# Last stage by VectorE alone, a ring of six tiles, and eight residual tiles kept in SBUF

### Which function is being tuned?

```python
def _rms(x, g):
    xf = x.astype(F32)
    y = xf * lax.rsqrt(jnp.mean(xf * xf, axis=-1, keepdims=True) + EPS)
    return (y * g.astype(F32)).astype(x.dtype)

def _hier_moe(h, w_grp, b_grp, w_exp, b_exp, w1, w3, w2):
    ...
    gate = jnp.sum(jax.nn.one_hot(e_id, N_EXPERTS, dtype=F32) * w_top[..., None], axis=1).astype(h.dtype)
    out = jnp.zeros_like(t)
    for e in range(N_EXPERTS):
        y = (jax.nn.silu(t @ w1[e]) * (t @ w3[e])) @ w2[e]
        out = out + gate[:, e:e + 1] * y
    return out.reshape(B, L, D)

def reference(x, c, ctx, ...):
    ...
    x = x + ga_a * (jnp.concatenate([na_out, hg_out], axis=-1) @ w_out[l])
    h = _rms(x, norm_ffn[l]) * (1.0 + sc_f) + sh_f
    x = x + ga_f * _hier_moe(h, w_grp[l], b_grp[l], w_exp[l], b_exp[l], w1[l], w3[l], w2[l])
    return _rms(x, norm_final)
```

### Which lines change?

The gate's product moves from GpSimd to VectorE, directly behind the sum, and the residual sum follows in the same iteration; the normalization comes one iteration later, no longer three. ScalarE's square follows one tile later, no longer two. The ring has six slots of yab and xt, no longer five. The last eight tiles' residuals stay in xres: they are neither stored in the second sequence's p4 nor loaded again. To keep xres free, the experts' weight buffers and the ring are placed around it, partly where hT was, which is no longer used by then.

```diff
--- before.py
+++ after.py
@@ -22,7 +22,7 @@
 OUTSIDE = -3.0e4
 NBLK = 79
 NSTR = 3
-NF = 5
+NF = 6
 C_IOTA, C_FIRST, C_P, C_ORD = 0, 128, 132, 133
 NDC = C_ORD + NBLK
 SB_BASE = 16512
@@ -199,6 +199,7 @@
             return PS[i // 2][:, (i % 2) * 512:(i % 2) * 512 + 512]
 
         G = Arena(nc, "g", SB_BASE)
+        hT_at = G.at
         hT = G.take("hT", [128, 8, SEQ], BF16)
         hcT = G.take("hcT", [128, 8, LC], BF16)
         ident32 = G.take("ident32", [128, 128], F32)
@@ -287,6 +288,7 @@
 
         A = Arena(nc, "p4", mix_end)
         xres = A.take("xres", [128, 8, D], F32)
+        xres_end = A.at
         garep = A.take("garep", [128, D], F32)
         Arep = A.take("Arep", [128, D], F32)
         shrep = A.take("shrep", [128, D], F32)
@@ -300,8 +302,13 @@
         hst = [A.take("hst%d" % i, [128, D], BF16) for i in range(3)]
 
         A = Arena(nc, "moe", base)
-        W13 = [A.take("W13_%d" % i, [128, 8192], BF16) for i in range(NSTR)]
-        W2 = [A.take("W2_%d" % i, [128, 4096], BF16) for i in range(NSTR)]
+        W13 = [A.take("W13_%d" % i, [128, 8192], BF16) for i in range(2)]
+        assert A.at <= mix_end
+        A = Arena(nc, "moe", xres_end)
+        W13 += [A.take("W13_2", [128, 8192], BF16)]
+        A2 = Arena(nc, "moe2", hT_at)
+        W2 = [A2.take("W2_%d" % i, [128, 4096], BF16) for i in range(NSTR)]
+        assert A2.at <= hT_at + 2 * 8 * SEQ
         hblk = [A.take("hblk%d" % i, [128, D], BF16) for i in range(4)]
         hTb = [A.take("hTb%d" % i, [128, 8, 128], BF16) for i in range(2)]
         sa = [A.take("sa%d" % i, [128, 512], F32) for i in range(2)]
@@ -341,7 +348,10 @@
         moe_end = A.at
 
         A = Arena(nc, "fin", base)
-        yab = [A.take("yab%d" % i, [128, 2, D], F32) for i in range(NF)]
+        yab = [A.take("yab%d" % i, [128, 2, D], F32) for i in range(4)]
+        assert A.at <= mix_end
+        A = Arena(nc, "fin", xres_end)
+        yab += [A.take("yab%d" % i, [128, 2, D], F32) for i in range(4, NF)]
         xt = [A.take("xt%d" % i, [128, D], F32) for i in range(NF)]
         nfrep = A.take("nfrep", [128, D], F32)
         ost = [A.take("ost%d" % i, [128, D], F32) for i in range(3)]
@@ -1362,7 +1372,8 @@
             for i in range(NT + 4):
                 if i < NT:
                     sp.wait_ge(*when(DVE, "x1", b, 2 * i + 1))
-                    sp.e.dma_start(out=x1_d[b * SEQ + i * 128:b * SEQ + (i + 1) * 128, :], in_=xres[:, i % 8, :]).then_inc(*done(X1S[i % 8], b, i))
+                    if b < NB - 1 or i < NT - 8:
+                        sp.e.dma_start(out=x1_d[b * SEQ + i * 128:b * SEQ + (i + 1) * 128, :], in_=xres[:, i % 8, :]).then_inc(*done(X1S[i % 8], b, i))
                 t = i - 4
                 if 0 <= t and t + 8 < NT:
                     x_load(t + 8)
@@ -1508,7 +1519,8 @@
                     lg_add(i // 4 - 2)
             lg_add(3)
             for i in range(NT - 8, NT):
-                dve.wait_ge(*when(X1S[i % 8], b, i))
+                if b < NB - 1:
+                    dve.wait_ge(*when(X1S[i % 8], b, i))
             for t in range(NT - 3, NT):
                 dve.wait_ge(*when(HS[t % 3], b, t))
             e.memset(tmp[0][:, 0:1], 0.0).then_inc(*done(DVE, "p4end", b))
@@ -1829,12 +1841,17 @@
             V.here(DVE, "end", "moe")
 
 
+        def held_x(i):
+
+            return xres[:, i % 8, :] if i >= NTT - 8 else xt[i % NF][:]
+
         def fin_load(sp, i):
             if i >= NF:
                 sp.wait_ge(*when(DVE, "ost", i - NF))
             y2 = y_d.rearrange("(k r) d -> r k d", k=2)
             sp.e.dma_start(out=yab[i % NF][:], in_=y2[i * 128:(i + 1) * 128, :, :]).then_inc(*done(YL[i % NF], i))
-            sp.e.dma_start(out=xt[i % NF][:], in_=x1_d[i * 128:(i + 1) * 128, :]).then_inc(*done(X1L[i % NF], i))
+            if i < NTT - 8:
+                sp.e.dma_start(out=xt[i % NF][:], in_=x1_d[i * 128:(i + 1) * 128, :]).then_inc(*done(X1L[i % NF], i))
 
         def fin_sp(sp):
             enter(sp, "moe")
@@ -1852,10 +1869,7 @@
                 sp.wait_ge(*when(OUT[(NTT - 3 + i) % 3], NTT - 3 + i))
 
         def fin_pool(pool):
-            for i in range(NTT):
-                ya, yb = yab[i % NF][:, 0, :], yab[i % NF][:, 1, :]
-                pool.wait_ge(*when(DVE, "ysum", i))
-                pool.e.tensor_tensor(yb, yb, garep2[i // NT][:], ALU.mult).then_inc(*done(POOL, "yga", i))
+            pass
 
         def fin_act(act):
             for i in range(NTT + 2):
@@ -1863,28 +1877,29 @@
                     ya = yab[i % NF][:, 0, :]
                     act.wait_ge(*when(YL[i % NF], i))
                     act.e.activation(ya, ya, AF.Copy, scale=g12[:, i, 0:1]).then_inc(*done(ACT, "y1", i))
-                t = i - 2
-                if t >= 0:
+                t = i - 1
+                if 0 <= t < NTT:
                     act.wait_ge(*when(DVE, "x2", t))
                     if t:
                         act.wait_ge(*when(ACT, "finsq", t - 1))
-                    act.e.activation(junk5[:], xt[t % NF][:], AF.Square, accum_out=ssq[:, t:t + 1]).then_inc(*done(ACT, "finsq", t))
+                    act.e.activation(junk5[:], held_x(t), AF.Square, accum_out=ssq[:, t:t + 1]).then_inc(*done(ACT, "finsq", t))
                     act.wait_ge(*when(ACT, "finsq", t))
                     act.e.activation(rstd[:, t:t + 1], ssq[:, t:t + 1], AF.Sqrt, bias=epsb[:], scale=1.0 / D).then_inc(*done(ACT, "finsqrt", t))
 
         def fin_dve(dve):
             e = dve.e
-            for i in range(NTT + 3):
+            for i in range(NTT + 1):
                 if i < NTT:
                     ya, yb = yab[i % NF][:, 0, :], yab[i % NF][:, 1, :]
                     dve.wait_ge(*when(ACT, "y1", i))
                     e.scalar_tensor_tensor(yb, yb, g12[:, i, 1:2], ya, ALU.mult, ALU.add).then_inc(*done(DVE, "ysum", i))
+                    dve.wait_ge(*when(DVE, "ysum", i))
+                    e.tensor_tensor(yb, yb, garep2[i // NT][:], ALU.mult).then_inc(*done(DVE, "yga", i))
+                    if i < NTT - 8:
+                        dve.wait_ge(*when(X1L[i % NF], i))
+                    dve.wait_ge(*when(DVE, "yga", i))
+                    e.tensor_tensor(held_x(i), held_x(i), yb, ALU.add).then_inc(*done(DVE, "x2", i))
                 t = i - 1
-                if 0 <= t < NTT:
-                    dve.wait_ge(*when(POOL, "yga", t))
-                    dve.wait_ge(*when(X1L[t % NF], t))
-                    e.tensor_tensor(xt[t % NF][:], xt[t % NF][:], yab[t % NF][:, 1, :], ALU.add).then_inc(*done(DVE, "x2", t))
-                t = i - 3
                 if t >= 0:
                     dve.wait_ge(*when(NFIN, "all"))
                     dve.wait_ge(*when(ACT, "finsqrt", t))
@@ -1892,7 +1907,7 @@
                     dve.wait_ge(*when(DVE, "finrec", t))
                     if t >= 3:
                         dve.wait_ge(*when(OUT[t % 3], t - 3))
-                    e.scalar_tensor_tensor(ost[t % 3][:], xt[t % NF][:], rstd[:, t:t + 1], nfrep[:], ALU.mult, ALU.mult).then_inc(*done(DVE, "ost", t))
+                    e.scalar_tensor_tensor(ost[t % 3][:], held_x(t), rstd[:, t:t + 1], nfrep[:], ALU.mult, ALU.mult).then_inc(*done(DVE, "ost", t))
 
         def fin_pe(pe):
             pass
```

### Where does the old version spend its time?

One profiled execution on the slowest core, in us unless ns is written; L12 is line 12 of the kernel. 1 busy time (PEld: TensorE's weight loads), 2 busy tenths in 40 slices (PEclk: granted clock), 3 DMA queues, 4 the chain that ended last, 5 costly groups with the idle time before them and its releaser, 6 DMA issues.

```text
span 2759.4 us, 33942 instructions; the slowest of 8 cores (2700.1 to 2759.4 us)
## 1 busy us (share of the span) xinstructions
PE 2006.5 (73%) x11101; PEld 1095.6 (40%) x11101; DVE 1352.1 (49%) x2362; ACT 1204.4 (44%) x2007; POOL 848.2 (31%) x678
## 2 busy tenths in 40 slices
PE   7977988886584895988878675594688898993000
PEld 7975433333343545433333343442344344441000
DVE  0014355537758674255545757687422222223777
ACT  0016365657866337155666867341122222222333
POOL 0000121114333140111204333132455555553443
PEclk9999999888796898999979887697799999997555
DMA  4454165742214357155681212453446564545887
GB/s 160 152 145 157 31 126 116 149 49 43 43 27 66 136 170 224 29 114 102 134 108 27 43 31 43 119 175 127 151 140 213 178 229 149 200 144 178 283 288 262
DMA packets 94012, 362.96 MB, mean 132 GB/s; under 512 B 30347, under 2 KB 30987, under 8 KB 79760
## 3 DMA queue, kind: packets, MB, share of 16 engines
q0 software_dynamic: 50720, 179.51, 28.0%
q1 hardware_dynamic: 43120, 181.28, 19.5%
HBM read 559.73 MB, written 133.69 MB: 251 GB/s over the span
## 4 chain that ended last, share of the span: by engine, by line
PE 55%; DVE 13%; ACT 13%; issue 9%; DMA 7%; another core or an unknown queue 1%; SPq 1%; DVEq 0%; POOL 0%; ACTq 0%; POOLq 0%
PE ps L1751 8%; PE ps L675 8%; PE ps L402 6%; PE ps L1758 6%; DMA yab<-ypair 4%; PE ps L1395 4%; PE ps L953 3%; PE ps L716 3%; PE ps L943 3%; PE ps L697 2%; PE ps L1420 2%; PE ps L649 2%; DVE ost L1895 2%; DVE P L814 2%; DVE lf L1177 1%
## 5 line engine op out<-in xcount | busy, mean ns | idle before, releaser
L1751 PE MATMUL ps<-W,hTb 128*128 128x512 bf16 x1264 | 307.3, 384 | 18.8 <-DVE hTb L1812 17.4
L675 PE MATMUL ps<-hT,wqk 128*128 128x512 bf16 x1024 | 242.4, 392 | 10.2 <-ACT hcT L466 6.7
L814 DVE SCALAR_TENSOR_TENSOR P<-ps,bias 128x256 f32<-128x256 f32 (+4 forms) x384 | 199.5, 570 | 83.4 <-PE ps L697 69.8
L1711 POOL DMA_INDIRECT W<-wbf,wid_u x158 | 159.1, 1007 | 216.3 <-PE ps L1751 144.3
L757 ACT ACTIVATE Pt<-P 128x768 bf16<-128x768 f32 (+2 forms) x192 | 163.7, 873 | 115.0 <-DVE P L814 113.4
L1801 ACT ACTIVATE yst<-ps 128x512 f32<-128x512 f32 x158 | 94.4, 597 | 261.6 <-PE ps L1758 184.1
L943 PE MATMUL ps<-hT,wq 128*128 128x512 bf16 x768 | 193.7, 412 | 14.3 <-ACT sig L1056 8.0
L1751 PEld LDWEIGHTS ps<-W,hTb 128*128 128x128 bf16 x1264 | 119.9, 99 | 158.7 <-issue 37.4
L1758 PE MATMUL ps<-W,uTb 128*128 128x512 bf16 x632 | 165.6, 385 | 14.4 <-DVE uTb L1820 7.7
L402 PE MATMUL ps<-scT,wst 128*128 128x3 f32 x768 | 164.0, 353 | 16.2 <-DMA wst<-w_mod 16.2
L402 PEld LDWEIGHTS ps<-scT,wst 128*128 128x128 f32 x768 | 163.9, 333 | 16.2 <-issue 16.2
(11 more groups left out here) (273 smaller groups left out, 4025.2 us busy)
## 6 DMA issues: line engine op xcount, KB each, us to landing
wbf<-w POOLq DMA_DIRECT2D x48, 1024.0 KB, 9.0
yab<-ypair SPq DMA_DIRECT2D x32, 1024.0 KB, 7.4
wst<-w_mod SPq DMA_DIRECT2D x12, 2048.0 KB, 8.2
bias<-biasg SPq DMA_DIRECT2D x16, 1408.0 KB, 12.9
xst<-x SPq DMA_DIRECT2D x32, 512.0 KB, 4.5
xres<-x SPq DMA_DIRECT2D x32, 512.0 KB, 5.5
x<-xres SPq DMA_DIRECT2D x32, 512.0 KB, 3.0
xt<-x SPq DMA_DIRECT2D x32, 512.0 KB, 8.3
```

What stands on the lines that cost most here:

```text
L675: i = pe.e.matmul(bank(6 + x), wqk[w][:, k, x * 128:(x + 1) * 128], hT[:, k, tsl], start=k == 0, stop=k == 7)
L814: i = e.scalar_tensor_tensor(dst, src, 0.125, bi, ALU.mult, ALU.add)
L1711: pool.e.indirect_dma_start(out=dst[n % NSTR][:], out_offset=None, in_=src, in_offset=bass.IndirectOffsetOnAxis(ap=wid_u[:, n:n + 1], axis ...
L1751: i = pe.e.matmul(bank(b_ + n % 2), hTb[n % 2][:, k, :], W13[n % NSTR][:, base_ + k * 512:base_ + (k + 1) * 512], start=k == 0, stop=k == 7)
```

### How fast was the old version?

| what | value |
|---|---|
| time, median of 3 runs | 2776.52 us (2744.64 to 2803.89) |
| profiled execution: time, span of its slowest core | 2760.89 us, 2759.4 us |
| spans of the eight cores | 2700.1 to 2759.4 us |
| VectorE, ScalarE, GpSimd, TensorE busy | 1352.1, 1204.4, 848.2, 2006.5 us |
| the gate's product on GpSimd, 32 times | 101.1 us, mean 3161 ns |
| yab loads, xt loads, issue to landing (median) | 7.4 us, 8.3 us |
| GB/s in the last three slices of 69 us | 283, 288, 262 |
| the chain of waits: DMA yab<-ypair | 4% of the span |

### What happened to the run time?

Faster: a run takes 1.0% less time than it did.

The change takes 0.9899 of the time before, 95% interval 0.9853 to 0.9946: of 2776.5 us some 28 us (15 to 41 us by the interval), which makes 2748 us. The forecast was 2731 us, 45 us less, with a range of 2702 to 2763. The medians of all 22 executions of each kernel, 2785.5 us with the change and 2780.0 us without, show no gain, since in many executions, most of those with the change among them, one die (cores 0 to 3, or 4 to 7) ends late or at a lower clock; the ratio leaves those out.

A forecast was written before the change was run, and what follows sets the result against it. The prediction took the last stage to be bound by a loop with too few loads in flight. 24 x 5.9 + 8 x 5.5 = 186 us plus about 9 is 195 against 240: 45 off 2776.5 gives 2731 us, range 2702 to 2763.

The forecast's parts named there:

- The old stage is bound by a loop: Last stage, 32 output tiles: with only one or two of five slots in flight, a loop sets 7.5 us per tile.
- The final product falls from 2.88 to 1.28 us: VectorE's final product per output tile: 2.88 us on average before, 1.28 us once GpSimd had finished.
- the 5.5 us of the forecast: VectorE's four passes per output tile with small gaps: about 5.5 us, said to bind the last eight tiles.
- 24 tiles at 5.9 us each, 142 us, by a rate of 355 GB/s: Last stage, 24 tiles: transfers of 2.1 MB per tile at 355 GB/s set 5.9 us each.
- fill and drain: Start and end of the last stage: about 9 us on top of the tiles' 186 us.
- 240 us as the stage before: Last stage before the change, from about 2519 us to the end at 2759.4 us: 240 us, 7.5 us per tile.
- The strongest way to the other side: Last stage: more loads only queue longer at 285 GB/s; only 4.2 MB left out counts, 15 us, about 2761 us.
- Stores left out and moved weight buffers lie off the path: The eight stores left out of the projection's stage and the moved weight buffers were said to lie off the path.
- a stage that VectorE alone sets: Opposite chance, last stage: transfers reach about 390 GB/s and VectorE's 186 us sets the stage; 2722 us.

### Why was the prediction right in direction and mechanism, and too high in its saving?

The main cause of the measured 1.0% is that more loads are in flight in the last stage. The stage takes 207 to 209 us in place of 234.5 us in the mean of the eight cores, 25 to 27 us, and the kernel 28 us less (0.9899 of 2776.5 us). Of this some 18 us come with the loads in flight, and 7 to 9 us with the eight residuals that are no longer loaded. The forecast was 45 us.

- *The old stage is bound by a loop: a slot of the ring is loaded again so late that too few loads are in flight.* Right. A ring of eight slots in the old kernel, with GpSimd's product and the old order kept, brought the stage from 234.5 to 217.0 us, and core 3's transfers from 285 to 322 GB/s. The last stage's part of the change (VectorE alone, the shorter order, six slots), with all residuals stored and loaded, gave 216.4 us, which is no more. So VectorE in place of GpSimd showed no gain beyond that of a deeper ring. The shorter order and the engine swap were not tried one by one.
- *The final product falls from 2.88 to 1.28 us.* Right: 1285 ns after. It did not count as long as the transfers set the pace. In the last eight tiles VectorE does set it, and takes 5.4 us per tile, against the 5.5 us of the forecast.
- *24 tiles at 5.9 us each, 142 us, by a rate of 355 GB/s.* This term was mis-sized. The bytes of these tiles, 50.3 MB, took core 5 of the changed kernel the 163 us from 2527 to 2690 us (23 us at 284 GB/s and 140 us at 313 GB/s with the DMA engines 0.99 busy), which is 6.8 us per tile, and 21 us more than forecast. The rest of its stage, 52 us, is what the forecast had for the last eight tiles and for fill and drain, 8 x 5.5 + 9 = 53 us; together that is the 214.7 us of this core, where 195 us were forecast. The 355 GB/s had been read from 23 us of core 3, in which the first loads stood together. The same opening window moved 284 GB/s on core 5 of the changed kernel and 267 GB/s on core 3 with the ring of eight: it was no measure of the rate that the stage can hold. What made it high can be read beside it: core 2 moved only 255 GB/s in those 23 us, whereas core 4 moved 328 GB/s beside the 284 of core 5, so that the two neighbours together had 610 and 612 GB/s.
- *240 us as the stage before.* Too high by about 6 us for a typical core. Core 3, the one that the page shows, had the longest last stage of the eight, 242.7 us; the mean was 234.5 us and the second die (cores 4 to 7) had 229.0 to 232.8 us. A forecast of 195 us from 240 us gave 45 us; 209.3 from 234.5 us is 25 us.
- *The strongest way to the other side: 285 GB/s is what each core gets when all eight load.* It did not come. In the kernel before, the eight cores moved 286 to 308 GB/s each from 2569 to 2680 us, core 3 the least of them; with the ring of eight they moved 303 to 334 GB/s from 2541 to 2680 us. Had the rate stayed, only the 15 us for the bytes left out would have remained. Leaving the eight residuals in place alone, with the old loop, shortened the stage by 3.4 us (231.1 us); on top of the loads in flight it was worth 7 to 9 us (216.4 us against 209.3 us on another chip, and 207.2 us). That fits bytes that count only where the transfers are the limit.
- *Stores left out and moved weight buffers lie off the path.* Right. With these alone the expert stage took 520 to 557 us on the first die and 508 to 519 us on the second, as with the buffers in their old places; and the span of cores 4 to 7 was 2707.7 us, against 2708.5 us before.

That the transfers bound the changed stage is shown from both sides. Without the 24 residual loads, 12.6 of 62.9 MB, it fell to 187.8 us, where VectorE was busy 143.5 of 155 us; the forecast had named 186 us for a stage that VectorE alone sets. With six store tiles in place of three, and all bytes kept, it stayed at 203.6 us and 0.98 busy, although the waits for stores had gone.

What holds the full engines at 313 to 328 GB/s is shared by two neighbouring cores; this can be read from the rows of the other cores in the trace of the change that took 2743.5 us. From 2600 to 2640 us cores 4, 5, 6 and 7 moved 321, 318, 333 and 318 GB/s, all 0.98 to 1.00 busy. From 2680 to 2690 us cores 0 to 3 were done or nearly done, and cores 4, 5, 6 and 7, in this order, show:

```profile
2680.00:2690.00 10.00, 0.00 (x0) 0.00 (x0) 9.24 (x11) 4.97 (x8) 0.00 (x0) 0.50 0.99 335
2680.00:2690.00 10.00, 0.00 (x0) 0.00 (x0) 7.57 (x8) 2.59 (x4) 0.00 (x0) 0.50 1.00 310
2680.00:2690.00 10.00, 0.00 (x0) 0.00 (x0) 1.45 (x2) 0.08 (x1) 0.00 (x0) 0.61 0.26 105
2680.00:2690.00 10.00, 0.00 (x0) 0.00 (x0) 8.54 (x10) 4.69 (x6) 0.00 (x0) 0.50 1.02 413
```

Core 7, whose neighbour core 6 was nearly done, rose to 413 GB/s with its engines as busy as before. Cores 4 and 5, both still loading, stayed at 335 and 310 GB/s, although all eight cores together had fallen from 2590 to 1268 GB/s. Cores 5 and 7 had the same kinds of transfers then, five loads of yab and five stores each from 2660 to 2690 us. So the limit is neither the engines of one core nor a sum over all eight: two neighbours that both load have some 640 to 650 GB/s together, and a busy share of 0.99 does not say that the engines are at their own peak. What it is that the two share is not shown.

Left open: why the expert stage is longer on some cores, by 12 us and more, up to some 130 us (627 us against 495 to 501). On one chip cores 0 to 3 had it, before as with the last stage, the placement or the ring changed alone; on another, cores 5 and 7, in the kernel before as with the change; on a third, with the change's own buffers and six store tiles, cores 0 to 3 again (526 to 566 us against 508 to 517). Which cores have it goes with the chip and not with the change; whether the change makes it longer there was not measured. Since the slowest core sets the time it can hide a gain of 17 us: the ring of eight alone was no faster by the slowest core (1.0106, interval 0.9989 to 1.0222) but 17 us shorter on the four cores with the even expert stage.

### What carries over to other kernels?

Count how many loads are really in flight, which is the ring's slots less the iterations between a tile's first and last use; a deeper ring can be worth as much as a faster engine. After that, size the new floor by the rate that a stage holds over all its tiles with the DMA engines full and the neighbouring core loading too, not by the best short window. And take the length of a stage from all cores, since the slowest core may owe its place to another stage.

### What did the runs show of the hardware?

- VectorE's final product, one scalar_tensor_tensor of 128x1024 in float32, took 3.03 us while GpSimd's product ran, and 1.28 us otherwise. In the kernel before, core 3:

```profile
2600.34 3.19 POOL L1858 TENSOR_TENSOR yab<-yab,garep 128x1024 f32<-128x1024 f32 x1 [3.17 <-DVE yab L1881]
...
2601.58 3.03 DVE L1895 SCALAR_TENSOR_TENSOR ost<-xt,rstd,nfrep 128x1024 f32<-128x1024 f32 x1 [0.17 <-DVE rstd L1891]
```

  GpSimd ends at 2603.53 us and VectorE at 2604.61 us, 1.08 us later. That is a little less than the 1.28 us that it takes otherwise, so it looks like an instruction that stood until GpSimd was done and then ran. The Trainium skill, "SBUF — State Buffer", section "SBUF: two separate sides", says that the two engines share one pair of ports as an exclusive lock, held for the whole instruction; these rows agree with that.
- A store of 512 KB landed in 3.2 us (median, kernel before, core 3) while the engines were 0.84 busy, and in 17.3 us (median, the change, core 5) at 0.99: here full DMA engines showed up as waits for the stores. Before and after:

```profile
DMA to landing us min/median/max: 2.6/3.2/6.7
...
out<-ost SPq DMA_DIRECT2D x22, 512.0 KB, 17.3
```

- The rate of full DMA engines depended on the neighbouring core: in the change's trace 310 to 335 GB/s while both loaded, 413 GB/s beside a core that was nearly done. The Trainium skill, "HBM Reference", section "Specifications (TRN2)", gives about 358 GB/s per core when both cores of a pair stream. The steady windows here, 313 to 328 GB/s with 0.98 to 0.99 of the engines busy, stay below that figure. No run here had one core alone throughout, but core 7 of the change held 413 GB/s for 10 us beside a core that moved 105.
